# A product-key expert layer: the first 128 tokens by gathered rows on VectorE, the other 384 by dense blocks on TensorE

**Profile.** The page is one execution under the profiler, slowest core; times in us unless marked ns, Lnnn a source line. Parts: engine busy times, 40 slices in busy tenths (PEclk is TensorE's granted clock), DMA queues, the critical chain, the costliest instruction groups (busy, mean ns, idle before and its releaser), DMA issues. The chain is left out here.

```text
span 8344.1 us, 63294 instructions
## 1 busy us (share of the span) xinstructions
PE 6593.9 (79%) x24968; PEld 3953.6 (47%) x24968; DVE 2392.4 (29%) x5358; ACT 1286.9 (15%) x2441; POOL 299.1 (4%) x351
## 2 busy tenths in 40 slices
PE   6866677686757776989857777777887779999998
PEld 3333566333346642544445555556344444444443
DVE  0152111104311111000055555555177442110001
ACT  0041011003201110000033333332011221000000
POOL 0000000000000000000011111111000000000000
PEclk9878899897878888999877777777899899999999
DMA  6102877221157735122110000000252335534442
GB/s 211 64 18 69 294 281 264 73 96 39 63 192 276 277 130 193 67 98 86 53 22 18 18 18 18 18 18 13 102 124 61 110 112 152 127 100 158 145 161 103
DMA packets 606070, 926.15 MB, mean 111 GB/s; under 512 B 55632, under 2 KB 425296, under 8 KB 591312
## 3 DMA queue, kind: packets, MB, share of 16 engines
q1 hardware_dynamic: 560192, 884.36, 32.3%
q10 hardware_dynamic: 40976, 20.97, 0.9%
q0 software_dynamic: 4608, 16.78, 0.5%
HBM read 728.03 MB, written 193.99 MB: 110 GB/s over the span
## 5 line engine op out<-in xcount | busy, mean ns | idle before, releaser
L2567 PE MATMUL PS<-HT,UT 128*128 128x512 f32 x2048 | 886.9, 593 | 0.0
L2601 PE MATMUL PS<-W,room 128*128 128x512 f32 x2048 | 879.1, 593 | 0.0
L291 PE MATMUL PS<-HT,W 128*128 128x512 f32 x1792 | 792.1, 603 | 94.6 <-PEq L107 94.6
L2601 PEld LDWEIGHTS PS<-W,room 128*128 128x128 f32 x2048 | 390.1, 190 | 488.8 <-issue 488.6
L2567 PEld LDWEIGHTS PS<-HT,UT 128*128 128x128 f32 x2048 | 387.1, 191 | 469.7 <-issue 469.4
L1062 PE MATMUL PS<-XT,W 128*128 128x128 f32 x5120 | 596.5, 278 | 7.8 <-ACT YB L1108 7.8
L1062 PEld LDWEIGHTS PS<-XT,W 128*128 128x128 f32 x5120 | 584.6, 194 | 22.8 <-issue 15.8
L291 PEld LDWEIGHTS PS<-HT,W 128*128 128x128 f32 x1792 | 347.0, 194 | 521.0 <-issue 519.5
L313 DVE COPY stage<-PS 128x512 f32<-128x512 f32 (+1 forms) x102 | 63.6, 623 | 1381.0 <-PE PS L291 948.0
L288 PE MATMUL PS<-W,HT 128*128 128x512 f32 x896 | 393.1, 602 | 34.3 <-PEq L107 34.3
L2700 DVE STREAM_TRANSPOSE UT<-W 128x1024 f32<-128x1024 f32 x128 | 158.8, 1242 | 688.8 <-PE PS L2567 667.7
(11 more groups left out here) (453 smaller groups left out, 8352.7 us busy)
## 6 DMA issues: line engine op xcount, KB each, us to landing
W<-in_w_in SPq DMA_DIRECT2D x42, 2048.0 KB, 8.6
W<-in_w_exp_gate SPq DMA_DIRECT2D x80, 1024.0 KB, 6.4
W<-in_w_exp_up SPq DMA_DIRECT2D x80, 1024.0 KB, 9.2
WD<-in_w_exp_down SPq DMA_DIRECT2D x80, 1024.0 KB, 11.0
W<-in_expert_u SPq DMA_DIRECT2D x512, 128.0 KB, 6.0
W<-in_expert_v SPq DMA_DIRECT2D x32, 2048.0 KB, 7.5
XB<-XS SPq DMA_DIRECT2D x80, 512.0 KB, 10.0
YS<-YB SPq DMA_DIRECT2D x80, 512.0 KB, 9.7
```

Source lines behind the costliest of these rows:

```text
L291: t = pe.matmul(ps, c.W[n][:, d, m * P:(m + 1) * P], h[:, d, 0:width], start=(d == 0), stop=(d == ND - 1))
L2567: t = pe.matmul(c.PS[e % 2][:], self.UT[e % self.AHEAD][:, d, :], c.HT[:, d, :], start=(d == 0), stop=(d == ND - 1))
L2601: t = pe.matmul(c.PS[2 * tt + col][:], self.GE[n % 3][:, q, tt * P:(tt + 1) * P], self.V[n % 2][:, q, col * BANK:(col + 1) * BANK], start= ...
```

**Old kernel.**

- time, median of 3 (lowest to highest): 8341.07 us (8340.95 to 8342.83)
- profiled execution, its own time: 8345.86 us, span 8344.1 us, mean granted clock 0.867
- busy in the span: TensorE, weight loads, VectorE, ScalarE, GpSimd: 6593.9, 3953.6, 2392.4, 1286.9, 299.1 us
- block products (`act_pe`), 2048 records: first starts at 6095.7 us, last at 7432.8 us
- gatings (`gate_vector`), 128: first starts at 7407.2 us, last at 8246.1 us
- moved by DMA in all: 926.15 MB, mean 111 GB/s

**Computes.**

```python
def _peer(h, w_query, sub_keys, expert_u, expert_v):
    t = h.reshape(n_tok, d)                              # 512 x 1024
    q = (t @ w_query).reshape(n_tok, 8, 2, 128)
    sc = jnp.einsum('thcd,hckd->thck', q, sub_keys)      # scores of 128 keys, twice
    s1, i1 = lax.top_k(sc[:, :, 0], 16)
    s2, i2 = lax.top_k(sc[:, :, 1], 16)
    cand = s1[..., :, None] + s2[..., None, :]           # 256 per head
    top_s, top_i = lax.top_k(cand, 16)
    experts = e1 * 128 + e2                              # from i1, i2 and top_i
    gates = softmax(top_s)
    # for each block of 128 tokens:
    act = gelu(einsum('td,tkd->tk', tb, expert_u[eb])) * gb
    y   = einsum('tk,tkd->td', act, expert_v[eb])
```

**Change tried.** The first 128 tokens leave the dense path. With the token on the partition, an indirect DMA of GpSimd fetches for each of the 128 picks the row of U of each token (512 KB), and VectorE forms the dot product with the token's row; after one Gelu over all 128 dots and the product with the gates, 128 more gathers fetch the rows of V, which VectorE adds up, weighted, in two sums. TensorE's blocks, the spreading, the gating and the output have 384 tokens. While experts are chosen, four blocks run per head where there were three. In the spreading there are 48 steps, each from the third on with one dot, and the turning of U stands ahead of the second step of each pair instead of behind it, from the fourth step on. Gathered rows of U have four buffers, those of V eight.

```diff
+    DENSE = S - P
+    PARTS = DENSE // PART
+    PICKED = HEADS2 * TOPK
...
-        self.FGE = scratch("FGE", [self.SETS, P, self.Q, S])
-        self.GD = scratch("GD", [S // self.PART, P, NKEYS, self.PART])
+        self.FGE = scratch("FGE", [self.SETS, P, self.Q, self.DENSE])
+        self.GD = scratch("GD", [self.PARTS, P, NKEYS, self.PART])
...
+        self.UG = [kb(30 + 4 * j, 4) for j in range(4)]
+        self.VG = [f[:, j * D:(j + 1) * D] for f in flat[0:2] for j in range(4)]
...
-            if 24 <= e < 56 and (e - 24) % 2 == 1:
-                k = (e - 24) // 2
+            if 32 <= e < 56 and e % 2:
+                k = (e - 32) // 2
...
-            t = pe.matmul(c.PS[e % 2][:], self.UT[e % self.AHEAD][:, d, :], c.HT[:, d, :], start=(d == 0),
+            t = pe.matmul(c.PS[e % 2][:, 0:self.DENSE], self.UT[e % self.AHEAD][:, d, :], c.HT[:, d, P:S], start=(d == 0),
...
-            for tt in (2, 3, 0, 1):
-                if n == 0 and q == 0 and tt == 0:
-                    pe.wait_ge(s.gelued, NKEYS)
+            for tt in range(1, NT):
                 for col in range(2):
-                    t = pe.matmul(c.PS[2 * tt + col][:], self.GE[n % 3][:, q, tt * P:(tt + 1) * P],
+                    t = pe.matmul(c.PS[2 * tt + col][:], self.GE[n % 3][:, q, (tt - 1) * P:tt * P],
...
-            self.act_pe(e + 1)
-            self.act_pe(e + 2)
-            e += 3
+            for k in range(1, 4):
+                self.act_pe(e + k)
+            e += 4
         self.chosen_pe()
-        for b in range(S // self.NB):
+        for b in range(self.DENSE // self.NB):
...
+        self.picked_scalar()
...
             v.tensor_tensor(x, x, self.G[n % 2][:, :, q, :], ALU.mult).then_inc(s.gated, 1)
+            if n:
+                self.sum_vector((n - 1) * Q + q)
+        if n == self.SETS - 1:
+            for q in range(Q):
+                self.sum_vector(n * Q + q)
...
+    def picked_gp(self):
+        c, g, s = self.c, self.c.g, self.s
+        row = lambda r: bass.IndirectOffsetOnAxis(ap=self.idx[:, r:r + 1], axis=0)
+        u, w = (self.A[name].rearrange("l e d -> (l e) d") for name in ("expert_u_2", "expert_v_2"))
+        g.wait_ge(s.indexed, 1)
+        for r in range(self.PICKED):
+            if r >= 4:
+                g.wait_ge(s.dotted, r - 3)
+            g.indirect_dma_start(out=self.UG[r % 4], out_offset=None, in_=u, in_offset=row(r)).then_inc(s.ug_landed[r % 4], 16)
+        g.wait_ge(s.ut_made, NKEYS)
+        for r in range(self.PICKED):
+            if r >= 8:
+                g.wait_ge(s.y_summed, r - 7)
+            g.indirect_dma_start(out=self.VG[r % 8], out_offset=None, in_=w, in_offset=row(r)).then_inc(s.vg_landed[r % 8], 16)
+
...
+    def dot_vector(self, r):
+        v, s = self.c.v, self.s
+        v.wait_ge(s.ug_landed[r % 4], 16 * (r // 4 + 1))
+        if r:
+            v.wait_ge(s.dotted, r)
+        v.scalar_tensor_tensor(out=self.unused, in0=self.UG[r % 4], scalar=1.0, in1=self.HN, op0=ALU.mult, op1=ALU.mult,
+                               accum_out=self.dots[:, r:r + 1]).then_inc(s.dotted, 1)
+
+    def picked_scalar(self):
+        a, s = self.c.a, self.s
+        a.wait_ge(s.dotted, self.PICKED)
+        a.activation(self.dots[:], self.dots[:], ACT.Gelu).then_inc(s.picked_gelued, 1)
+
+    def picked_gates_vector(self):
+        v, s = self.c.v, self.s
+        for y in self.Y:
+            v.wait_ge(s.act_summed, NKEYS)
+            v.memset(y, 0.0).then_inc(s.cleared, 1)
+        v.wait_ge(s.cleared, 2)
+        v.wait_ge(s.picked_gelued, 1)
+        v.tensor_tensor(self.wg[:], self.dots[:], self.SEL[0][:, 0, :], ALU.mult).then_inc(s.wg_made, 1)
+        v.wait_ge(s.wg_made, 1)
+
+    def sum_vector(self, r):
+        v, s = self.c.v, self.s
+        y = self.Y[r % 2]
+        v.wait_ge(s.vg_landed[r % 8], 16 * (r // 8 + 1))
+        if r >= 2:
+            v.wait_ge(s.y_summed, r - 1)
+        v.scalar_tensor_tensor(out=y, in0=self.VG[r % 8], scalar=self.wg[:, r:r + 1], in1=y, op0=ALU.mult,
+                               op1=ALU.add).then_inc(s.y_summed, 1)
+
+    def add_first_vector(self):
+        c, v, s = self.c, self.c.v, self.s
+        y = self.Y[0]
+        v.wait_ge(s.y_summed, self.PICKED)
+        v.tensor_tensor(y, y, self.Y[1], ALU.add).then_inc(s.first_added, 1)
+        v.wait_ge(s.first_added, 1)
+        v.tensor_tensor(y, y, c.GROW[:, 3, :], ALU.mult).then_inc(s.first_added, 1)
+        v.wait_ge(s.first_added, 2)
+        v.tensor_tensor(c.X[:, 0, :], c.X[:, 0, :], y, ALU.add)
 
...
-        e = self.AHEAD
+        e, r = self.AHEAD, 0
         for h in range(HEADS2):
-            for _ in self.choose_vector(h):
+            for part in self.choose_vector(h):
                 self.turn_vector(e)
                 e += 1
+        self.index_vector()
         self.chosen_vector()
-        for b in range(S // self.NB):
-            self.spread_vector(b)
-            if b % 2:
+        for b in range(self.DENSE // self.NB):
+            if b % 2 and b > 1:
                 self.turn_vector(e)
                 e += 1
+            self.spread_vector(b)
+            if b >= 2:
+                self.dot_vector(r)
+                r += 1
         while e < NKEYS:
             self.turn_vector(e)
             e += 1
+            for _ in range(2 if r < 54 else 1):
+                if r < self.PICKED:
+                    self.dot_vector(r)
+                    r += 1
+        while r < self.PICKED:
+            self.dot_vector(r)
+            r += 1
+        self.picked_gates_vector()
         for n in range(self.SETS):
             self.gate_vector(n)
+        self.add_first_vector()
         self.add_vector()
```

More of the change, by code:

```diff
@@ L2371, in __init__ @@
         self.UT = [sb(c, st, "UT", [P, ND, P]) for _ in range(self.AHEAD)]
-        self.GEB = [sb(c, st, "GEB", [P, self.Q, S]) for _ in range(2)]
-        self.XN = [self.GEB[i // 2][:].rearrange("p q t -> p (q t)")[:, (i % 2) * D:(i % 2 + 1) * D] for i in range(NT)]
+        self.GEB = [sb(c, st, "GEB", [P, self.Q, self.DENSE]) for _ in range(2)]
+        self.XN = [u[:].rearrange("p b f -> p (b f)") for u in self.UT]
+        self.GB = [g[:].rearrange("p q t -> p (q t)")[:, 0:BANK] for g in self.GEB]
+        self.HN, self.unused = c.GROW[:, 1, :], c.GROW[:, 2, :]
+        self.Y = self.XN[0:2]
+        self.idx, self.idf = sb(c, st, "idx", [P, self.PICKED], I32), sb(c, st, "idf", [P, self.PICKED])
+        self.dots, self.wg = sb(c, st, "dots", [P, self.PICKED]), sb(c, st, "wg", [P, self.PICKED])
         self.SEL = [sb(c, st, "SEL", [P, NT, HEADS2 * TOPK]) for _ in range(3)]
-        self.GT = [sb(c, st, "GT", [P, S]) for _ in range(3)]
+        self.GT = [sb(c, st, "GT", [P, self.DENSE]) for _ in range(3)]
         self.V16 = [sb(c, st, "V16", [P, NT, TOPK]) for _ in range(2)]
@@ L2381, in __init__ @@
         self.ss, self.rs = sb(c, st, "ss", [P, 3, NT]), sb(c, st, "rs", [P, NT])
-        room = sb(c, st, "room", [P, 40 * 256])
+        room = sb(c, st, "room", [P, 46 * 256])
         kb = lambda at, n: room[:, at * 256:(at + n) * 256]
@@ L2394, in __init__ @@
         self.ONE = [[kb(8 * j + 4 * k, 4).rearrange("p (n f) -> p n f", f=P) for k in range(2)] for j in range(3)]
-        self.GE = [kb(8 * j, 8).rearrange("p (q t) -> p q t", q=self.Q) for j in range(3)]
-        self.G = [kb(24 + 8 * j, 8).rearrange("p (x q t) -> p x q t", x=S // self.PART, q=self.Q) for j in range(2)]
+        self.GE = [kb(6 * j, 6).rearrange("p (q t) -> p q t", q=self.Q) for j in range(3)]
+        self.G = [kb(18 + 6 * j, 6).rearrange("p (x q t) -> p x q t", x=self.PARTS, q=self.Q) for j in range(2)]
+        self.UG = [kb(30 + 4 * j, 4) for j in range(4)]
+        self.VG = [f[:, j * D:(j + 1) * D] for f in flat[0:2] for j in range(4)]
     def load_u(self, n):
@@ L2439, in sync @@
                 self.load_query_weights(2)
-            if e == 11:
+            if e == 13:
                 sp.wait_ge(s.q_summed, 2 * 4)
                 self.load_query_weights(3)
-            if 24 <= e < 56 and (e - 24) % 2 == 1:
-                k = (e - 24) // 2
+            if 32 <= e < 56 and e % 2:
+                k = (e - 32) // 2
                 sp.wait_ge(s.spread, (k + 1) * self.PART // 4)
@@ L2506, in norm_vector @@
                             quarters(shift), ALU.add).then_inc(s.rowed, 1)
+        v.wait_ge(s.rowed, NT)
+        v.tensor_tensor(self.HN, self.XN[0], shift, ALU.add).then_inc(s.first_rowed, 1)
         for B in range(0, ND, 2):
@@ L2574, in chosen_pe @@
         for j in range(3):
-            for i in range(NT):
-                t = pe.transpose(c.PS[4 + j][:, i * P:(i + 1) * P], self.SEL[j][:, i, :], c.ident[:])
+            for i in range(1, NT):
+                t = pe.transpose(c.PS[4 + j][:, (i - 1) * P:i * P], self.SEL[j][:, i, :], c.ident[:])
             t.then_inc(s.chosen_turned, 1)
@@ L2651, in act_scalar @@
             a.wait_ge(s.ge_stored[n % 2], 16 * (n // 2))
```

(36 more changed lines are left out.)

**Estimate beforehand.** The prediction took mutual VectorE-TensorE waiting to bound the spreading, and TensorE alone the 72 blocks and the output. It stated -616 + 38 = -578 us, giving about 7760 us (7763 before rounding), range 7690 to 7880.

**Outcome.** The kernel now needs 6.2% less time.

The changed kernel takes 7823.11 us (median; lowest 7818.58) against 8341.01 us for the kernel before on the same chip. The ratio is 0.9378, with a 95% interval of 0.936 to 0.9397: 518 us less. One of the four runs of the changed kernel was disturbed (9083.19 us) and does not count in the ratio. The profiled executions have spans of 8344.1 and 7816.8 us, 527.3 us apart.

What follows compares the result with a forecast made beforehand.

Steps and rivals of the forecast that it cites:

- the output at 220 us less: Output stage: 6 products per expert row block instead of 8, 658 us instead of 878, so -220.
- 15 us of new waits: Output stage: 15 us lost to waits, set against the 220 us gained there.
- the 72 blocks: TensorE-bound blocks after the spreading: 370 us instead of 494 with 384 tokens per block, so -124.
- 15 us for late data: The 72 blocks after the spreading: 15 us lost to dots that arrive late.
- the hand-over: Passage from blocks to output: first gating waits for the last dots, a Gelu and two clears, +8 us.
- the ring opens: Spreading: turning one cycle later ends the mutual waiting of VectorE and TensorE; 24 cycles of 10.4 us, 250 instead of 545.
- -295: Spreading: 250 us instead of 545, from 24 cycles of 10.4 us after the turning moves one cycle later.
- +38: Losses set against the gains: 15 us late dots in the blocks, 8 us handing over, 15 us output waits.
- the stages forecast at nothing: Outside spreading, blocks and output no change; the 32 blocks while experts are chosen cost what 24 did.
- The danger named: Data movement: 256 gathers of 512 KB; landing only one per 7.5 us they take 1920 us, kernel about 8400; slower 0.02.

**Why the prediction was right in the main and wrong in one step.**

**The main cause.** The forecast was 7760 us, 7690 to 7880; the changed kernel took 7823.11 us. TensorE bounds the blocks and the output, and its products got a quarter shorter or fewer. With nothing but that done to the kernel before (the first 128 tokens' expert sum left out), it took 7917.35 us against 8349.11: 432 us, where the whole change gave 518. The prediction had named this. It forecast the output at 220 us less with 15 us of new waits against it, and the output got 220.6 less. It forecast the 72 blocks at 124 us less, with 15 us for late data and 8 for the hand-over against it: 101, and they gave 107.4.

**The rest of the gain is the spreading.** It took 533.4 us in the kernel before, 489.6 with shorter products alone, and 336.4 in the changed kernel. Of these last 153 us, 80 are there also with the turning of U left in its old place (409.5 us, with 48 steps instead of 64 and the dots among them), and 73 come from moving it. Against them the changed kernel does eight more blocks while experts are chosen (301.9 us instead of 264.8), and its blocks take 17 us more.

**The new work is nearly free.** The prediction let 256 gathers, 128 dots and 128 sums run under TensorE, and most of them do: in the output TensorE is busy in 659.44 of 660 us, beside 219.35 us of VectorE and 266 GB/s. With nearly all gathers taken out the kernel took 7782.01 us, 41 us less than the changed kernel's 7823.11; at most 2 us of that lay in the output. The 15 us of waits forecast for the output did not come: no weighted sum waited for its rows, with eight buffers and a median landing time of 10.5 us. The hand-over to the output, forecast at 8 us, is a gap of 3.3 us on TensorE. The 15 us for dots that arrive late in the blocks came out at 13.7 us (with the gathers taken out), but that agreement is partly luck. VectorE did wait 19.8 us for gathered rows there, yet TensorE's only wait for VectorE, 9.9 us, stands behind a turning that waited 17.55 us for the ordinary rows of U, not behind a dot.

**The step that failed: "with the turning one cycle later the ring opens".** From it the prediction took 10.4 us per cycle of two spreading steps, 250 us in all. The stage took 336.4 us, 14.0 per cycle. A cycle is an even step, an odd step and a block; the change moved VectorE's turning of U from behind the odd step to ahead of it. Moved by this one place, the turning still waits for the block of the cycle before, which stands behind that cycle's odd step on TensorE. The loop has lost only the even step: turning, odd step, TensorE's spreading and its block remain. Three runs show it. In the kernel before, the move alone gave 89 us (8257.26 against 8346.26), 86.3 of them in the spreading: 2.7 us in each of 32 cycles, where a step is 3.2, and every turning still waited for a block. Undone in the changed kernel it costs 76 us (7898.71). And moved by two places instead of one the loop does open: 9.79 us per usual cycle, VectorE with no wait for TensorE inside it, 243.3 us in all, 7734.18 us for the kernel. The forecast 250 us was close to the cost of that kernel, not of this one.

**What makes 14.0 of the loop.** At full clock a cycle is 11.71 us; two of 23 are. In fourteen it is 13.2 to 13.5 us, because part of TensorE's work in it runs at the lower clock: the second spreading and the block behind it take 3.62 and 5.43 us in one such cycle, 2.48 and 6.61 in another, instead of 2.05 and 5.33. Both come after TensorE has waited 2.71 us for hot vectors, but so do the pairs at full speed; what makes the difference between these cycles was not tried. Five cycles of 16.6 to 20.5 us contain a wait for rows of U, 43.4 us together, and 8.5 when the gathers are gone. Part of these waits is the order in which the queue issues: the rows that the longest of them waited for (it ended at 6640.76 us) were issued from 6616.59 us on, behind a store for which the queue had waited 26 us, because that store needs a spreading. Part is traffic: a piece of U landed in a median of 8.7 us in the spreading, and in 6.9 with the gathers gone. No run separates the two.

**The sum.** The terms of the prediction, -295, -124, -220 and +38, add up to -601 and not to the -578 it states, so it should have said 7740 us. The two spans differ by 527.3 us, 74 less than 601. Spreading and blocks together were forecast at 396 us less and gave 304.4, a miss of 92, of which 86 are the cycle of 14.0 us instead of 10.4. The output gave 16 us more than forecast, and the stages forecast at nothing 2. The range held the time, but that the stated 7760 us lies nearer to the measured 7823 than 7740 does is luck: the slip in the sum happened to point against the failed step.

**The danger named.** Gathers that land one per 7.5 us did not occur: with several in flight the output issued one every 4.8 us (128 between 7117.0 and 7728.6 us). The prediction wanted about 270 GB/s in each stage; the spreading moved 186, the blocks 261, the output 266. The Trainium skill, "DMA: Bandwidth & Descriptors", section "Anatomy of one DMA — SWDGE (gpsimd) path", fits 2.0 us plus the bytes at 436 GB/s, an estimate of 3.2 us for 512 KB. The shortest landing of such a gather in the changed kernel is 4.1 us, and beside this traffic the medians are 8.2 us for rows of U and 10.5 us for rows of V, so here the measurement decides.

**What to carry to other kernels.**

When two engines wait for each other, write the loop down before pricing a reordering: which iteration's result the moved instruction waits for, and what still stands between. Moving it by one place takes out only what it jumps over; the loop opens when the result waited for is old enough to be there already. A dense stage bound by TensorE can give part of its rows to a gathered path on VectorE nearly free, as long as its data is there in time. Here eight buffers were enough for the gathered rows of V (no wait), while four left 19.8 us of waits for those of U; size them by the landing time under load, not by that of a quiet stage.

**What the runs showed of the hardware that was not expected.**

- The same eight products of 128x128 with 128x384 took 5.33 us or 6.61 us within two neighbouring cycles, at a granted clock of 1.00 and 0.87 over the cycle. With the turning put back, the slow time fell on a spreading that TensorE does while VectorE prepares the next step (3.64 us instead of about 2), and the block ran at full clock. Taking work out of a loop can so move the slow clock from where it delays nothing to where it does: the loop lost 5.6 us of VectorE's work (an even step and two dots) and only 3.8 us of time (17.19 to 13.39). In the cycle at full clock it lost 5.5 (11.71).
- The 128 gathers of V, 512 KB each, landed in 4.2 to 13.9 us (median 10.5) beside 266 GB/s of total traffic, and the 128 of U in 4.1 to 15.4 us (median 8.2), where sixteen in an earlier layer needed 4.2 to 6.6; VectorE did not wait once for those in the output.
- In the block stage the DMA engines' share reached 1.00 at 261 GB/s, while the output moved 266 GB/s at 0.72. The block stage loads U in pieces of 128 KB beside the gathers, the output V in pieces of 2048 KB; whether that is the cause was not tried.
- A dot product over 1024 elements with its sum took 1.185 us and 0.08 us for reading the sum, the weighted sum of the same size 1.278 us.
